# Transposing attention probabilities on VectorE instead of TensorE in a hybrid decoder layer

## The chip, the cores and the metric

The kernel runs on all 8 cores of one Trainium2 chip, the same program on each with its own tokens. The metric is the device time in microseconds of the slowest core. Each core has TensorE (matrix multiply, out of SBUF into PSUM), VectorE (DVE in the profile), ScalarE (ACT), GpSimd (POOL), SyncE (SP, which only issues transfers here) and 16 DMA engines. The engines run their own instruction streams and meet at semaphores.

## The reference

One step of a decoder layer for 1024 prompt tokens and 8 x 8 sample tokens, model width 1024, all float32. In short:

```python
h = rmsnorm(x, g_mix);  z = h @ w_in
u, q, k, v, gl = split(z)                        # 512, 512, 128, 128, 2 x 1024 columns
a = pool_mix(u)                                  # trailing means over 2, 4, 8, 16 rows, minus the row, times w_pool_grp
# attention: 8 heads of 64, 2 key heads; 128-query blocks see their own and the previous 128 keys
s = q @ k.T * 0.125, masked;  p = softmax(concat(s, sink))[..., :-1]
o = p @ v
ga, gb = sigmoid(gl)
x = x + (ga * (a @ w_branch_pool) + gb * (o @ w_branch_attn)) @ w_out
x = x + conv_ffn(rmsnorm(x, g_ffn))              # up 2 x 2816, causal conv of width 3, silu gate, down
y = rmsnorm(x, g_final)
```

The keys, values, pooling rows and convolution rows that the next step needs are outputs too.

## The kernel before

Each core takes one block of 128 prompt tokens and one sample of 8 tokens; with the 2 rows before the block that the convolution needs that makes 138 columns ("own"), and 128 more columns ahead give the previous keys. Activations lie transposed, channels on the 128 partitions and tokens along the free dimension. All weights come as tiles of 128 x 128. Eight tiles are a "unit" (one output block of 128 channels), two units a pair of 1 MB; SP loads the pairs in order of use into a ring of 11 slots, each as soon as TensorE is done with what lay there (`units_done`).

TensorE's order is written out by hand: k and v, the four q, the four u (pooling input) with the score matmuls between them, then 16 gate units `gate0` to `gate15`. The rest of the attention is set between the gates, so that the softmax on the other engines runs beside gate matmuls:

- after gate6: the transposes of `xprob` (`turn_xprob`, L392), the probabilities of the sample tokens and the two extra rows
- after gate7: the transposes of `prob` (`turn_prob`, L400): 2 key heads x 2 key blocks x 4 query heads, 16 transposes of 128 x 128 into four PSUM banks; then the two pooling matmuls `mix0` and `mix1` (`mix_pool`, L409)
- after gate9: `attend_x` (L420); after gate10: `attend` (L427), the product of `probT` with the values

After gate15 come the branch units, which need `oT` and `aT`, then out, up and down, 231 us into the span.

VectorE's order is fixed too. It ends the softmax with the division of `prob` (L677), one instruction for each key head v, 128 queries on the partitions and 4 x 256 keys along the free dimension. Then it copies the transposed `xprob` out of PSUM (L681, L682), the four tiles of `probT` (L686), reads mix0 and mix1 into `aT` with two instructions each (L691), and copies the attention's results into `oT` (L697, L703). L703 writes partitions 0 to 63 with its first instruction and 64 to 127 with its second.

PSUM sets a tie between the two orders. The entries k, v, q, u, gate0 to gate7, mix0, mix1, gate8 to gate15 take three banks in turn (entry number modulo 3), and `start_acc` (L307) makes TensorE wait until the entry three places earlier has been read. mix0 is entry 18 and mix1 entry 19, both read by VectorE (L691); gate9 is entry 21 and gate10 entry 22. So gate9 waits for VectorE's read of mix0 and gate10 for that of mix1; the other gates wait for ScalarE, which reads the gates (L526).

POOL computes the pooling sums (L812 to L819), of which mix0 needs the result `d`.

Of the kernel before, what the change touches and what calls it, by code (L numbers as in the profile page):

```python
# [12 lines left out]
P = 128  # L13
D = 1024
KD = D // P
# [7 lines left out]
COLS = FAR + OWN  # L23
# [13 lines left out]
NKV = 2  # L37
NQ = 4
WIN = 128
SCALE = HD ** -0.5  # L40
MASKED = -1e30
KEYS = FAR + HP + BLOCK
NEAR = slice(HP, HP + WIN)
SMALL = DEC_T + HP
XKEYS = WIN + WIN + SMALL
XROWS = HD + NQ * EXTRA
# [31 lines left out]
SCORES = 4  # L78
# [46 lines left out]
def hybrid_layer(nc, x, weights, vectors, tables, pool_w, pool_state, conv_state, cache_k, cache_v,  # L125
                 y_out, u_out, k_out, v_out, cache_k_out, cache_v_out, tail_out):
    with ExitStack() as ctx:
# [8 lines left out]
        def tile(name, shape, at=None, dt=F32):  # L136

            if at is None:
                at = free_at[0]
                free_at[0] += size(shape)  # L140
                assert free_at[0] <= nc.sbuf_usable_end, (name, free_at[0], nc.sbuf_usable_end)
            return nc.alloc_sbuf_tensor_at(name, [P] + shape, dt, offset=at)

        def overlay(at, shapes):
            tiles = []
            for name, shape, *dt in shapes:
                tiles.append(tile(name, shape, at, *dt))
                at += size(shape)
            return tiles, at
# [10 lines left out]
        ident, ones = tile("ident", [P]), tile("ones", [P])  # L160
# [16 lines left out]

        early_at = free_at[0]
        early, end = overlay(early_at, [
            ("sqx", [KD, COLS]), ("prob", [NKV, NQ, 2 * WIN]), ("probT", [NKV, 2, NQ * WIN]), ("vtok", [3, P]),  # L180
            ("xprob", [XKEYS]), ("xprobT", [3, P]), ("qx", [P]), ("ks", [SMALL]), ("vs", [SMALL]),
            ("sum2", [NG, U_EXT]), ("sum4", [NG, U_EXT]), ("table", [N_TABLE]),
            ("big", [NKV * NQ]), ("minus", [NKV * NQ]), ("psum", [NKV * NQ]), ("esink", [NKV * NQ]), ("prec", [NKV * NQ]),
# [6 lines left out]
        PS = ctx.enter_context(nc.psum_tensor("PS", [P, 8, 512], F32))  # L190

        def sem(name):
            return ctx.enter_context(nc.semaphore(name))
# [9 lines left out]
        units_done, mix_full, down_full = sem("units_done"), sem("mix_full"), sem("down_full")  # L203
        ssq_full, vtok_full, xscores_full, scores_full = (sem("ssq_full"), sem("vtok_full"), sem("xscores_full"),
                                                          sem("scores_full"))
        xturn_full, turn_full, xo_full, o_full = sem("xturn_full"), sem("turn_full"), sem("xo_full"), sem("o_full")

        y_added = sem("y_added")
        free = {"dve": sem("read_by_dve"), "act": sem("read_by_act"), "y": y_added}
# [5 lines left out]
        xprob_done, prob_done, xturned, turned, xo_done, o_done = (sem("xprob_done"), sem("prob_done"), sem("xturned"),  # L215
                                                                   sem("turned"), sem("xo_done"), sem("o_done"))
# [79 lines left out]
        def _(pe):  # L296
            def weight(tile_no):

                pair, n = divmod(tile_no, 16)
                if pair == 0:  # L300
                    if n % 4 == 0:
                        pe.wait_ge(w_first[n // 4], 16)
                elif n == 0:
                    pe.wait_ge(w_in[pair % RING], landed(2 * pair))
                return ring[:, pair % RING, n, :]
# [36 lines left out]
            for n in range(KD):  # L342
                x_ready(n)
                first, last = n == 0, n == KD - 1
                ins = pe.matmul(keys, weight(2 * n), xg[:, n, :], start=first, stop=last)  # L345
                if last:
                    ins.then_inc(units_done, 1)
                ins = pe.matmul(values, weight(2 * n + 1), xg[:, n, :], start=first, stop=last)
# [6 lines left out]
            def project_u(g):  # L355
                unit(U_U + g, start_acc(f"u{g}")[:, 0:COLS - U_FIRST], lambda n: xg[:, n, U_FIRST:COLS])
# [12 lines left out]
            pe.transpose(PS[:, AUX, P:2 * P], vT[:, HP + WIN:KEYS], ident[:, :])  # L369
            pe.transpose(PS[0:SMALL, AUX, 2 * P:3 * P], vs[:, :], ident[:, :]).then_inc(vtok_full, 1)  # L370
            project_u(0)
# [3 lines left out]
            for c in range(NQ):  # L375
                for v in range(NKV):
                    rows = slice(v * HD, (v + 1) * HD)
                    ins = pe.matmul(PS[:, SCORES + 2 * v + c // 2, (c % 2) * 2 * WIN:(c % 2 + 1) * 2 * WIN],  # L378
                                    qT[rows, c, MAIN], kT[rows, HP:KEYS], start=True, stop=True)
# [5 lines left out]
            pe.wait_ge(cache_in, 32)  # L385
            pe.matmul(PS[:, AUX, 0:WIN], qx[:, :], kT[:, NEAR], start=True, stop=True)
            pe.matmul(PS[:, AUX, WIN:2 * WIN], qx[:, :], ckT[:, :], start=True, stop=True)
# [9 lines left out]
                    ins = pe.transpose(PS[0:keys.stop - keys.start, AUX, n * P:(n + 1) * P], xprob[:, keys], ident[:, :])  # L397
                ins.then_inc(xturn_full, 1)

            def turn_prob():  # L400
                pe.wait_ge(prob_done, NKV)
                for v in range(NKV):
                    for kt in range(2):
                        for c in range(NQ):
                            ins = pe.transpose(PS[:, SCORES + 2 * v + kt, c * P:(c + 1) * P],  # L405
                                               prob[:, v, c, kt * WIN:(kt + 1) * WIN], ident[:, :])
                        ins.then_inc(turn_full, 1)

            def mix_pool(n):  # L409

                out = start_acc(f"mix{n}")
                if n == 0:
                    pe.wait_ge(d_done, 1)
                    pe.wait_ge(pool_in, 32)
                for i in range(2):
                    g = 2 * n + i
                    ins = pe.matmul(out[:, i * OWN:(i + 1) * OWN], wgrp[:, g, :], d[:, g, :], start=True, stop=True)  # L417
                ins.then_inc(mix_full, 1)

            def attend_x():  # L420
                pe.wait_ge(xturned, 1)
                pe.matmul(PS[:, AUX, 0:P], vtok[:, 0, :], xprobT[:, 0, :], start=True, stop=False)
                pe.matmul(PS[:, AUX, 0:P], cv[:, :], xprobT[:, 1, :], start=False, stop=False)
                pe.matmul(PS[:, AUX, 0:P], vtok[0:SMALL, 2, :], xprobT[0:SMALL, 2, :], start=False, stop=True)\
                    .then_inc(xo_full, 1)

            def attend():  # L427
                pe.wait_ge(turned, 2 * NKV)
                for kt in range(2):
                    for v in range(NKV):  # L430
                        rows = slice(v * HD, (v + 1) * HD)
                        ins = pe.matmul(PS[rows, SCORES + 2 * v, :], vtok[:, kt, rows], probT[:, v, kt, :],  # L432
                                        start=kt == 0, stop=kt == 1)
                ins.then_inc(o_full, 1)


            between = {6: turn_xprob, 7: turn_prob, 9: attend_x, 10: attend}
            for n in range(2 * KD):
                out = start_acc(f"gate{n}")[:, 0:OWN]
                if n == 0:  # L440
# [35 lines left out]
            for i, (m, k) in enumerate(DOWN):  # L476
# [5 lines left out]
                ins = pe.matmul(acc(f"down{m}")[:, 0:TOKENS], w, act[:, k, :], start=k == 0, stop=k == NFF - 1)  # L482
# [86 lines left out]
        def _(dve):  # L569
# [18 lines left out]
            for k in range(KD):  # L588
# [4 lines left out]
                if k >= 3 and k % 2:  # L593

                    n = k // 2
# [35 lines left out]
            dve.tensor_copy(vtok[:, 0:2, :], twice(AUX, P))  # L631
            dve.tensor_copy(vtok[0:SMALL, 2, :], PS[0:SMALL, AUX, 2 * P:3 * P]).then_inc(vtok_done, 1)
            read_u(0)
# [35 lines left out]
            link(dve.tensor_tensor(xstat[:, 2:3], xstat[:, 2:3], xstat[:, 3:4], ALU.add))  # L669
            link(dve.reciprocal(xstat[:, 4:5], xstat[:, 2:3]))  # L670
            dve.tensor_scalar(xprob[:, :], xprob[:, :], xstat[:, 4:5], None, ALU.mult).then_inc(xprob_done, 1)
            for v in range(NKV):
                heads = slice(v * NQ, (v + 1) * NQ)
                dve.wait_ge(exp_done, v + 1)
                link(dve.tensor_tensor(psum[:, heads], psum[:, heads], esink[:, heads], ALU.add))
                link(dve.reciprocal(prec[:, heads], psum[:, heads]))
                dve.tensor_tensor(prob[:, v, :, :], prob[:, v, :, :],  # L677
                                  prec[:, heads].unsqueeze(2).to_broadcast([P, NQ, 2 * WIN]), ALU.mult).then_inc(prob_done, 1)

            dve.wait_ge(xturn_full, 1)  # L680
            dve.tensor_copy(xprobT[:, 0:2, :], twice(AUX, P))  # L681
            dve.tensor_copy(xprobT[0:SMALL, 2, :], PS[0:SMALL, AUX, 2 * P:3 * P]).then_inc(xturned, 1)  # L682
            for v in range(NKV):
                for kt in range(2):
                    dve.wait_ge(turn_full, 2 * v + kt + 1)
                    dve.tensor_copy(probT[:, v, kt, :], PS[:, SCORES + 2 * v + kt, :]).then_inc(turned, 1)  # L686
            for n in range(2):
                dve.wait_ge(mix_full, n + 1)
                for i in range(2):
                    g = 2 * n + i  # L690
                    ins = dve.tensor_scalar(aT[:, g, :], acc(f"mix{n}")[:, i * OWN:(i + 1) * OWN],  # L691
                                            vec[:, V_PSCALE + g:V_PSCALE + g + 1], None, ALU.mult)
                ins.then_inc(free["dve"], 1)
            dve.wait_ge(xo_full, 1)
            for v in range(NKV):
                rows = slice(v * HD, (v + 1) * HD)
                ins = dve.tensor_copy(oT[rows, :, 0:EXTRA],  # L697
                                      PS[rows, AUX, v * HD:v * HD + NQ * EXTRA].rearrange("p (c t) -> p c t", c=NQ))
            ins.then_inc(xo_done, 1)
            dve.wait_ge(o_full, 1)  # L700
            for v in range(NKV):
                rows = slice(v * HD, (v + 1) * HD)
                ins = dve.tensor_copy(oT[rows, :, MAIN], PS[rows, SCORES + 2 * v, :].rearrange("p (c t) -> p c t", c=NQ))  # L703
# [170 lines left out]
def shape_tables(core):  # L874
# [12 lines left out]
    for v in range(NKV):  # L887
        for c in range(NQ):
            for t in range(EXTRA):
# [4 lines left out]
                else:  # L894
                    query = first - HP + t - DEC_T
                    row[0:WIN] = np.where(sees(query, token[NEAR]), 0.0, MASKED)
                    row[2 * WIN + DEC_T:] = np.where(sees(query, token[0:HP]), 0.0, MASKED)
# [101 lines left out]
```

## Time and profile before

| | us |
|---|---|
| median of 3 runs (239.25 to 242.6) | 240.59 |
| the profiled execution, whole | 240.13 |
| its span on the slowest core, core 6 | 238.3 |
| spans of the eight cores | 235.5 to 238.3 |
| TensorE busy on core 6 | 224.4 (94%) |
| VectorE busy on core 6 | 88.4 (37%) |

The profile is that of the slowest core. Times in it are counted from the start of the span; the execution's own time is 1.8 us longer than the span. A float32 matmul counts as two instructions (x16 is a unit of eight), a transpose as one. The granted clock is given as a share of TensorE's full speed: 1.00 is 2.4 GHz and 0.50 is 1.2 GHz.

### The profile page before, as it was taken

The page shows a single profiled execution, that of the slowest core. Times are in us where ns is not written, and L with a number is a line of the kernel's source. Part 1 is how long each engine was busy: PE and PEld are TensorE (multiplying, and loading weights), DVE is VectorE, ACT ScalarE, POOL GpSimd, SP SyncE. Part 2 cuts the span into 40 slices and gives each one's busy share as a digit, 9 for nine tenths or more (in the row PEclk, how much of TensorE's full clock was granted, in tenths as well). Part 3 has the DMA queues.
Part 4 walks back from the last instruction along what each step waited for, and adds up shares of the span by engine and source line. Part 5 has one row for each costly group of instructions (what it writes and reads, how often), then busy time and mean ns, then how long its engine had stood idle before and what let it go on. Part 6 is the DMA issues. An engine that isn't in the chain of part 4 may idle for free.

```text
span 238.3 us, 4400 instructions; the slowest of 8 cores (235.5 to 238.3 us)
## 1 busy us (share of the span) xinstructions
PE 224.4 (94%) x1818; PEld 218.7 (92%) x1818; DVE 88.4 (37%) x304; ACT 56.0 (23%) x136; POOL 30.8 (13%) x74
## 2 busy tenths in 40 slices
PE   6667999999999999999999999999999999999990
PEld 5556989999979999999999999999999999999980
DVE  1420639905120343112464554646556461000013
ACT  3230203710001000223542332424233251000010
POOL 0000540781000000442000000000000022111110
PEclk9799999999999999999999999999999999999996
DMA  6999999999999999999999999988988870000002
GB/s 128 245 307 322 311 269 299 331 321 308 332 337 318 326 337 345 330 340 330 329 329 340 322 340 298 297 285 272 309 250 285 269 268 0 3 0 3 0 0 95
DMA packets 10675, 60.34 MB, mean 253 GB/s; under 512 B 1504, under 2 KB 2416, under 8 KB 3872
## 3 DMA queue, kind: packets, MB, share of 16 engines
q1 hardware_dynamic: 10080, 58.92, 77.6%
q0 software_dynamic: 288, 0.84, 0.9%
q8 instruction: 14, 0.23, 0.4%
q10 hardware_dynamic: 288, 0.31, 0.4%
q14 instruction: 5, 0.04, 0.1%
HBM read 58.66 MB, written 1.40 MB: 252 GB/s over the span
## 4 chain that ended last, share of the span: by engine, by line
PE 84%; DMA 6%; DVE 3%; ACT 3%; SPq 2%; issue 0%; DVEq 0%
PE PS L329 63%; PE PS L482 17%; DMA ring<-weights 6%; ACT prob L520 2%; SPq L270 1%; PE PS L378 1%; PE PS L432 1%; PE PS L405 1%; SPq L269 1%; ACT L526 1%; DVE big L647 0%; DVE prob L640 0%; DVE yg L768 0%; PE PS L417 0%; PE PS L490 0%
## 5 line engine op out<-in xcount | busy, mean ns | idle before, releaser
L329 PE MATMUL PS<-h2g,ring 128*128 128x138 f32 x704 | 83.4, 280 | 0.0
L329 PEld LDWEIGHTS PS<-h2g,ring 128*128 128x128 f32 x704 | 83.2, 189 | 0.0
L482 PE MATMUL PS<-act,ring 128*128 128x136 f32 x352 | 40.9, 279 | 0.0
L482 PEld LDWEIGHTS PS<-act,ring 128*128 128x128 f32 x352 | 40.8, 190 | 0.0
L543 ACT ACTIVATE conv<-ext,vec 128x138 f32<-128x138 f32 x44 | 19.7, 495 | 52.1 <-DVE ext L725 52.1
L329 PEld LDWEIGHTS PS<-hn,ring 128*128 128x128 f32 x256 | 30.6, 189 | 1.3 <-issue 0.8
L329 PE MATMUL PS<-hn,ring 128*128 128x138 f32 x256 | 31.5, 281 | 0.2 <-ACT gates L526 0.2
L737 DVE SCALAR_TENSOR_TENSOR conv<-ext,vec,conv 128x138 f32<-128x138 f32 x88 | 27.8, 358 | 0.8
L329 PE MATMUL PS<-xg,ring 128*128 128x138 f32 (+1 forms) x128 | 17.0, 288 | 1.6 <-DMA ring<-weights 1.6
L724 DVE TENSOR_TENSOR ext<-PS,inv 128x138 f32<-128x138 f32 x22 | 6.6, 302 | 32.0 <-PE PS L329 32.0
L329 PEld LDWEIGHTS PS<-xg,ring 128*128 128x128 f32 x128 | 16.2, 189 | 2.5 <-DMA ring<-weights 2.1
L329 PE MATMUL PS<-mixed,ring 128*128 128x138 f32 x128 | 15.3, 280 | 0.0
L329 PEld LDWEIGHTS PS<-mixed,ring 128*128 128x128 f32 x128 | 15.2, 189 | 0.0
L762 DVE TENSOR_TENSOR y<-PS,x 128x8 f32<-128x8 f32 x8 | 1.3, 167 | 34.3 <-PE PS L482 34.3
L849 POOL COPY tails<-ext 128x44 f32<-128x44 f32 x2 | 0.5, 266 | 82.2 <-DVE ext L725 82.2
L526 ACT ACTIVATE gates<-PS 128x138 f32<-128x138 f32 x16 | 4.4, 286 | 27.3 <-PE PS L329 27.2
L345 PE MATMUL PS<-xg,ring 128*128 128x266 f32 x16 | 5.9, 458 | 4.8 <-DMA ring<-weights 4.8
L712 DVE TENSOR_TENSOR branch<-PS,gates 128x276 f32<-128x276 f32 x8 | 3.6, 446 | 17.9 <-PE PS L329 17.9
L563 ACT ACTIVATE yg<-y,vec 128x138 f32<-128x138 f32 x8 | 3.3, 408 | 28.6 <-DVE y L763 28.6
L533 ACT ACTIVATE h2g<-x,vec 128x138 f32<-128x138 f32 x8 | 3.3, 410 | 27.4 <-DVE x L719 27.4
L345 PEld LDWEIGHTS PS<-xg,ring 128*128 128x128 f32 x16 | 3.4, 222 | 6.2 <-issue 5.5
L329 PE MATMUL PS<-aT,ring 128*128 128x138 f32 x64 | 8.8, 280 | 0.0
(136 smaller groups left out, 177.7 us busy)
## 6 DMA issues: line engine op xcount, KB each, us to landing
ring<-weights SPq DMA_DIRECT2D x53, 1024.0 KB, 17.8
xT<-x SPq DMA_DIRECT2D x4, 266.0 KB, 7.1
ring<-weights SPq DMA_DIRECT2D x4, 256.0 KB, 7.8
u<-uext POOLq DMA_DIRECT2D x1, 336.0 KB, 8.5
table<-tables SPq DMA_DIRECT2D x1, 297.0 KB, 15.8
wgrp<-pool_w SPq DMA_DIRECT2D x1, 256.0 KB, 18.2
y<-yg SPq DMA_DIRECT2D x1, 192.0 KB, 1.9
y<-yg ACTq DMA_DIRECT2D x1, 192.0 KB, 2.2
```

The lines of the kernel that those rows point to most:

```text
L269: sp.dma_start(xT[:, 2 * n:2 * n + 2, :], x[:, 2 * n:2 * n + 2, :]).then_inc(x_in[n], 16)
L329: ins = pe.matmul(out, w, row(n), start=n == 0, stop=n == count - 1)
L345: ins = pe.matmul(keys, weight(2 * n), xg[:, n, :], start=first, stop=last)
L482: ins = pe.matmul(acc(f"down{m}")[:, 0:TOKENS], w, act[:, k, :], start=k == 0, stop=k == NFF - 1)
L520: a.activation(prob[:, v, c, :], prob[:, v, c, :], ACT.Exp, bias=minus[:, h:h + 1], accum_out=psum[:, h:h + 1])
L526: a.activation(gates[:, n // KD, n % KD, :], acc(f"gate{n}")[:, 0:OWN], ACT.Sigmoid)\
L533: a.activation(h2g[:, m, :], x2[:, m, :], ACT.Copy, scale=gain).then_inc(h2g_done, 1)
L543: a.activation(conv[:, j % 2, val, :], ext[:, j, val, CSTATE:EXT], ACT.Identity, bias=conv_vec[:, 3, val, j:j + 1], scale=conv_vec[:, 2, v ...
L563: a.activation(yg[:, m, :], y2[:, m, :], ACT.Copy, scale=vec[:, V_GFIN + m:V_GFIN + m + 1]).then_inc(yg_done, 1)
L712: dve.tensor_tensor(branch[:, m % 2, :, :], acc(f"branch{m}")[:, 0:2 * OWN].rearrange("p (a n) -> p a n", a=2), gates[:, :, m, :], ALU.mul ...
L724: dve.tensor_tensor(ext[:, j, 0, CSTATE:EXT], acc(f"up{j}")[:, 0:OWN], inv[:, 0:OWN], ALU.mult)
L737: ins = dve.scalar_tensor_tensor(rows, ext[:, j, val, tap:tap + OWN], conv_vec[:, tap, val, j:j + 1], rows, ALU.mult, ALU.add)
```

## The change

The 16 transposes on TensorE, their four copies and the semaphore `turn_full` between them are gone. VectorE transposes `prob` straight from SBUF to `probT` in SBUF, in blocks of 32 x 32: for each key head v, 16 instructions, one for each pair of a 32-partition group i of the queries and a group j of the keys. Each reads 32 partitions with 8 blocks of 32 columns (4 heads x 2 key halves) and writes 32 partitions with 8 blocks of 32. The output's partition group j changes with every instruction. `probT` is laid out as head, then key half, so `attend` reads four runs of 128 columns in place of one of 512. The first 16 stand ahead of the copies of `xprobT` in VectorE's order, the second 16 between these and the reads of mix0 and mix1. `attend` waits for all 32.

```diff
-            ("sqx", [KD, COLS]), ("prob", [NKV, NQ, 2 * WIN]), ("probT", [NKV, 2, NQ * WIN]), ("vtok", [3, P]),
+            ("sqx", [KD, COLS]), ("prob", [NKV, NQ, 2 * WIN]), ("probT", [NKV, NQ, 2 * WIN]), ("vtok", [3, P]),
...
-            def turn_prob():
-                pe.wait_ge(prob_done, NKV)
-                for v in range(NKV):
-                    for kt in range(2):
-                        for c in range(NQ):
-                            ins = pe.transpose(PS[:, SCORES + 2 * v + kt, c * P:(c + 1) * P],
-                                               prob[:, v, c, kt * WIN:(kt + 1) * WIN], ident[:, :])
-                        ins.then_inc(turn_full, 1)
...
-                pe.wait_ge(turned, 2 * NKV)
+                pe.wait_ge(turned, NKV * QUADS * QUADS)
...
-                        ins = pe.matmul(PS[rows, SCORES + 2 * v, :], vtok[:, kt, rows], probT[:, v, kt, :],
+                        ins = pe.matmul(PS[rows, SCORES + 2 * v, :], vtok[:, kt, rows], probT[:, v, :, kt * WIN:(kt + 1) * WIN],
...
-            between = {6: turn_xprob, 7: turn_prob, 9: attend_x, 10: attend}
+            between = {6: turn_xprob, 9: attend_x, 10: attend}
...
+            def turn_prob(v):
+                dve.wait_ge(prob_done, v + 1)
+                blocks = prob[:, v, :, :].rearrange("p c (t n) -> p (c t) n", t=2)
+                turned_blocks = probT[:, v, :, :].rearrange("p c (t n) -> p (c t) n", t=2)
+                for i in range(QUADS):
+                    for j in range(QUADS):
+                        own, other = slice(i * QUAD, (i + 1) * QUAD), slice(j * QUAD, (j + 1) * QUAD)
+                        dve.transpose(turned_blocks[other, :, own], blocks[own, :, other]).then_inc(turned, 1)
...
+            turn_prob(0)
             dve.wait_ge(xturn_full, 1)
             dve.tensor_copy(xprobT[:, 0:2, :], twice(AUX, P))
             dve.tensor_copy(xprobT[0:SMALL, 2, :], PS[0:SMALL, AUX, 2 * P:3 * P]).then_inc(xturned, 1)
-            for v in range(NKV):
-                for kt in range(2):
-                    dve.wait_ge(turn_full, 2 * v + kt + 1)
-                    dve.tensor_copy(probT[:, v, kt, :], PS[:, SCORES + 2 * v + kt, :]).then_inc(turned, 1)
+            turn_prob(1)
```

VectorE from the last division of `prob` to the reads of the mix banks, before:

```order
L677 TENSOR_TENSOR prob<-prob,prec 128x1024 [waits dve_step]
L681 COPY xprobT<-PS 128x256 [waits xturn_full]
L682 COPY xprobT<-PS 10x128
L686 COPY probT<-PS 128x512 [waits turn_full] x4
L691 TENSOR_SCALAR aT<-PS,vec 128x138 [waits mix_full]
L691 TENSOR_SCALAR aT<-PS,vec 128x138
```

And of the change (whose line numbers differ by a few):

```order
L680 TENSOR_TENSOR prob<-prob,prec 128x1024 [waits dve_step]
L673 STREAM_TRANSPOSE probT<-prob 32x8x32 [waits prob_done]
L673 STREAM_TRANSPOSE probT<-prob 32x8x32 x15
L685 COPY xprobT<-PS 128x256 [waits xturn_full]
L686 COPY xprobT<-PS 10x128
L673 STREAM_TRANSPOSE probT<-prob 32x8x32 [waits prob_done]
L673 STREAM_TRANSPOSE probT<-prob 32x8x32 x15
L692 TENSOR_SCALAR aT<-PS,vec 128x138 [waits mix_full]
L692 TENSOR_SCALAR aT<-PS,vec 128x138
```

The reads of the mix banks into `aT` now stand behind 32 transposes, where they stood behind four copies.

TensorE from gate7 (the first two rows) to gate9 (the last two), before:

```order
L329 MATMUL PS<-hn,ring 128x138 [waits read_by_act]
L329 MATMUL PS<-hn,ring 128x138 x7
L405 MATMUL PS<-ident,prob 128x128 [waits prob_done]
L405 MATMUL PS<-ident,prob 128x128 x15
L417 MATMUL PS<-d,wgrp 128x138 [waits pool_in,d_done,read_by_act]
L417 MATMUL PS<-d,wgrp 128x138
L417 MATMUL PS<-d,wgrp 128x138 [waits read_by_act]
L417 MATMUL PS<-d,wgrp 128x138
L329 MATMUL PS<-hn,ring 128x138 [waits w_in9,read_by_act]
L329 MATMUL PS<-hn,ring 128x138 x7
L329 MATMUL PS<-hn,ring 128x138 [waits read_by_dve]
L329 MATMUL PS<-hn,ring 128x138 x7
```

And of the change:

```order
L331 MATMUL PS<-hn,ring 128x138 [waits read_by_act]
L331 MATMUL PS<-hn,ring 128x138 x7
L410 MATMUL PS<-d,wgrp 128x138 [waits pool_in,d_done,read_by_act]
L410 MATMUL PS<-d,wgrp 128x138
L410 MATMUL PS<-d,wgrp 128x138 [waits read_by_act]
L410 MATMUL PS<-d,wgrp 128x138
L331 MATMUL PS<-hn,ring 128x138 [waits w_in9,read_by_act]
L331 MATMUL PS<-hn,ring 128x138 x7
L331 MATMUL PS<-hn,ring 128x138 [waits read_by_dve]
L331 MATMUL PS<-hn,ring 128x138 x7
```

The transposes have left; gate9 keeps its wait for VectorE (`read_by_dve`), which counts the read of mix0.

## Rows read from the trace of the kernel before

**Rows 1.** The page: span, and the shares of the chain that ended last.

```profile
span 238.3 us, 4400 instructions; the slowest of 8 cores (235.5 to 238.3 us)
PE 84%; DMA 6%; DVE 3%; ACT 3%; SPq 2%; issue 0%; DVEq 0%
```

**Rows 2.** The chain in order of time: start us, us, what.

```profile
54.33 1.89 PE PS L329 x16
56.22 1.75 PE PS L405 x16
57.97 0.94 PE PS L417 x8
58.91 3.77 PE PS L329 x32
...
65.63 1.87 PE PS L432 x8
```

**Rows 3.** VectorE's timeline: start us, us, operation, count, idle time before it.

```profile
46.34 1.52 DVE L677 TENSOR_TENSOR prob<-prob,prec 128x1024 f32<-128x1024 f32 x1
54.37 0.42 DVE L681 COPY xprobT<-PS 128x256 f32<-128x256 f32 x1 [6.51 <-PE PS L397]
54.71 0.27 DVE L682 COPY xprobT<-PS 10x128 f32<-10x128 f32 x1
56.70 2.48 DVE L686 COPY probT<-PS 128x512 f32<-128x512 f32 x4 [1.72 <-PE PS L405]
59.10 1.16 DVE L691 TENSOR_SCALAR aT<-PS,vec 128x138 f32<-128x138 f32 x4
...
67.55 1.39 DVE L703 COPY oT<-PS 64x512 f32<-64x512 f32 x2 [3.56 <-PE PS L432]
```

**Rows 4.** VectorE's groups, 20 to 75 us: count, busy us, mean ns, idle before.

```profile
L686 DVE COPY probT<-PS 128x512 f32<-128x512 f32 x4 | 2.5, 684 | 1.7 <-PE PS L405 1.7
...
L703 DVE COPY oT<-PS 64x512 f32<-64x512 f32 x2 | 1.4, 688 | 3.6 <-PE PS L432 3.6
L691 DVE TENSOR_SCALAR aT<-PS,vec 128x138 f32<-128x138 f32 x4 | 1.2, 352 | 0.0
...
L681 DVE COPY xprobT<-PS 128x256 f32<-128x256 f32 x1 | 0.4, 425 | 6.5 <-PE PS L397 6.5
```

**Rows 5.** TensorE's timeline at the start, the two longest waits for weights.

```profile
7.79 0.69 PE L345 MATMUL PS<-xg,ring 128*128 128x266 f32 x2 [2.94 <-DMA ring<-weights]
...
16.99 0.69 PE L345 MATMUL PS<-xg,ring 128*128 128x266 f32 x2 [1.89 <-DMA ring<-weights]
```

**Rows 6.** Stretches on core 6: busy time by engine, granted clock, DMA share, GB/s.

```profile
8.00:9.00 1.00, 1.00 (x5) 0.86 (x5) 0.61 (x2) 0.61 (x1) 0.00 (x0) 0.91 1.14 215
9.00:12.00 3.00, 3.00 (x8) 2.25 (x8) 2.04 (x5) 0.68 (x2) 0.00 (x0) 0.50 0.94 237
12.00:13.00 1.00, 1.00 (x6) 0.79 (x5) 0.00 (x0) 0.00 (x0) 0.00 (x0) 0.88 1.00 341
20.00:231.00 211.00, 210.17 (x1764) 207.46 (x1765) 80.49 (x282) 49.65 (x126) 30.41 (x69) 1.00 0.81 261
```

**Rows 7.** Cores 3 and 5: TensorE's wait for weights, the stretch 8 to 15.

```profile
PE PS L345 <- DMA ring<-weights: 4.1, 1, 4.1
8.00:15.00 7.00, 6.09 (x14) 4.73 (x15) 4.34 (x10) 3.43 (x5) 0.00 (x0) 0.51 1.00 334
...
PE PS L345 <- DMA ring<-weights: 4.3, 1, 4.3
8.00:15.00 7.00, 5.84 (x18) 4.71 (x19) 4.40 (x10) 3.43 (x5) 0.00 (x0) 1.00 1.03 346
```

**Rows 8.** POOL's timeline in the same stretch, and VectorE's L677 beside it.

```profile
44.59 0.32 POOL L815 TENSOR_SCALAR sum<-sum 128x153 f32<-128x153 f32 x1
45.00 1.08 POOL L817 TENSOR_TENSOR sum<-sum,table 128x18 f32<-128x18 f32 x1
...
49.22 0.22 POOL L817 TENSOR_TENSOR sum<-sum,table 128x18 f32<-128x18 f32 x1
...
53.50 0.63 POOL L819 TENSOR_TENSOR d<-sum,uext 128x8 f32<-128x8 f32 x2
...
44.77 1.22 DVE L677 TENSOR_TENSOR prob<-prob,prec 128x1024 f32<-128x1024 f32 x1
```

More of the change, by code:

```diff
@@ L43 @@
 NEAR = slice(HP, HP + WIN)
+QUAD = 32
+QUADS = P // QUAD
 SMALL = DEC_T + HP
@@ L205, in hybrid_layer @@
                                                           sem("scores_full"))
-        xturn_full, turn_full, xo_full, o_full = sem("xturn_full"), sem("turn_full"), sem("xo_full"), sem("o_full")
+        xturn_full, xo_full, o_full = sem("xturn_full"), sem("xo_full"), sem("o_full")
         y_added = sem("y_added")
```

## The prediction

> **What bounds the kernel now.** I read the page first, then the chain of waits in order of time, then VectorE's timeline in the same stretch, then the groups of VectorE's instructions for the prices, and last TensorE's clock. The page puts 84% of the chain that ended last on TensorE and 3% on VectorE [rows 1]. Over 20 to 231 us TensorE is busy 210.17 of 211 us at the full granted clock [rows 6]. So a microsecond taken from or added to TensorE's own sequence there reaches the end whole, and work of VectorE costs something only where TensorE waits for it. Weights are no cover or threat for a later TensorE: the ring is filled ahead, and no DMA is issued, moved or removed by this change.
>
> The place is 54 to 68 us [rows 2]: gate7 ends at 56.22, the 16 transposes of L405 take 1.75, mix0 and mix1 take 0.94 (L417), gate8 and gate9 take 3.77 (1.885 each, so gate9 starts at 60.80), then attend_x and gate10 follow and the attention itself (L432). VectorE has finished the probabilities at 46.34 + 1.52 = 47.86 and then idles 6.51 us until TensorE has transposed xprob; it copies xprobT, then the four probT tiles (2.48 us), and only then reads mix0 and mix1 into aT, from 59.10 [rows 3]. That last piece matters: gate9 writes the PSUM bank that mix0 had (entry 21 and entry 18, modulo 3), so TensorE waits there for VectorE's read of mix0, and at gate10 for that of mix1. Before, mix0 is read at 59.10 + 0.62 = 59.72 (the 0.62 is worked out below), 1.08 us ahead of gate9.
>
> **Part 1: what TensorE loses.** 16 transposes, 1.75 us on the chain [rows 2]. Without them mix0 would start at 56.22, gate8 at 57.16 and gate9 be wanted at 59.05. mix0 needs POOL's d, done at 53.50 + 0.63 = 54.13 [rows 8], 2.1 us ahead; if that cover went, the wait would move from gate9 to mix0, at the same price. Gain: 1.75 us. The four copies of probT (2.48 us) and their waits for TensorE also go, all on VectorE beside TensorE's work.
>
> **Part 2: what VectorE gains in work.** 32 transposes, each of 32 partitions and 256 elements per partition (8 blocks of 32). No row of before has such an instruction, so I bound it. A copy of 256 elements takes 425 ns and one of 512 takes 684 ns [rows 4], so 1.01 ns per element and a fixed part of 0.17 us.
> - Lower end: instructions overlap. The four copies of L686 take 2.48 together, so they start (2.48 - 0.684) / 3 = 0.60 apart, 0.085 less than each lasts. For 256 elements that is 0.34 us.
> - Middle: they don't overlap. The two copies of L703, the first into partitions 0 to 63, the second into 64 to 127, take 1.39 at 688 ns each: 0.70 apart, 0.014 more than one lasts [rows 3, 4]. For 256 elements that is 0.44 us.
> - Upper end: a transpose streams at half the rate of a copy, 256 x 1.01 ns more: 0.425 + 0.26 + 0.014 = 0.70 us.
>
> I take 0.44, since L703 is the nearest row: like it, each transpose writes other partitions than the one before it.
>
> The Trainium skill has a rule on this (VectorE: DVE Perf Modes, "Two Vector instructions with no wait between them"): an instruction whose output starts in another group of 32 partitions than the last output is held until all earlier ones have finished. L703 against L686 agrees, 0.70 against 0.60. By that rule all transposes but the first of each half are held, and the time is that of 0.44; without it, that of 0.34, the first rival. The same page ("The three transpose paths") lists 311 ns for a VectorE transpose of 128 x 128 in bf16; an estimate from it, with 128 more elements at 1.01 ns, is 0.44 too.
>
> **Part 3: where that lands.** On VectorE, in its order: the first 16 run in the idle stretch, 47.86 + 16 x 0.44 = 54.90, just past the 54.37 at which xprobT could be copied. The two copies of xprobT take 0.61 (54.37 to 54.71 + 0.27), to 55.51; attend_x, wanted after gate9, is not held up. The second 16: 55.51 + 7.04 = 62.55. Then aT: four instructions in 1.16 at 352 ns, so 0.27 apart, and mix0 is read after two, 0.27 + 0.352 = 0.62, at 63.17. gate9, ready at 59.05, starts at 63.17 instead of 60.80: **+2.37 us**, with TensorE idle for 4.12. mix1 is read 0.54 later, during gate9; attend's own wait for the transposes is over by 62.55 and costs nothing. Behind it, VectorE's oT copies still have the five gates 11 to 15 (five times 1.885) before branch0 asks for them, and ACT and POOL wait for nothing of VectorE's here. Nothing later on TensorE has a wait that could swallow the delay [rows 6].
>
> **Part 4: the clock.** An idle TensorE lost its clock in this trace. After the wait of 2.94 us that ended at 7.79 [rows 5] the granted clock fell to 0.50, that is from 2.4 to 1.2 GHz, for 0.18 + 3 + 0.24 = 3.4 us [rows 6], though TensorE was working again by then; 1.7 us of work were lost. After the wait of 1.89 us it stayed. On core 3 the wait was 4.1 us and the clock was down for nearly 7 us; core 5 waited 4.3 us and kept its clock [rows 7]. So for an idle stretch of 4.12 us I expect one fall with three chances in four, price 1.7 us, once or twice. Bounds: 0 and 3.4. I take **+1.7 us**.
>
> **Sum.** 2.37 + 1.71 = +4.1 us on the profiled execution's 240.13: **244.2 us**. That execution lies 0.46 below the median of the runs shown, 240.59.
>
> **Rivals.**
> 1. The transposes overlap, 0.34 us each. The first half is done at 53.30, VectorE waits for 54.37, copies until 54.98, ends the second half at 60.42 and has read mix0 at 61.04: +0.24, idle 1.99, and a wait of 1.89 left the clock up [rows 5]. 240.13 + 0.24 = 240.4. For it: L686 overlaps. Against it: L703, which changes partitions, doesn't. The point between a gain and a loss is 0.325 us each ((60.80 - 0.62 - 54.98) / 16). Chance 0.14.
> 2. Same stall, but the clock holds, as on core 5: 240.13 + 2.4 = 242.5. Chance 0.16.
> 3. All hidden: the gain of 1.75 is kept, 238.4. It needs 0.22 us each ((59.05 - 0.62 - 54.98) / 16), less than the 256 x 1.01 ns that the stream alone takes in the copies. Chance 0.04.
> 4. Clearly slower: VectorE streams a 4-byte transpose at half the rate of a copy, 0.70 us each. First half to 59.06, copies to 59.67, second half to 70.87, mix0 read at 71.49: +10.7, with the clock +12.4, 252.5. It decides from about 0.46 us each on: there the sum passes 2% (4.8 us). For it: a transpose has to gather 32 rows before it can write one, which no row of before shows the price of. Against it: nothing in the rows. Chance 0.12.
> 5. VectorE and POOL shut each other out. POOL works on the pooling sums until 54.13 [rows 8], just where the first 16 transposes go. It happened here: an 18-element instruction of L817 took 1.08 us beside VectorE's L677, against 0.22 at 49.22. Against it: L677 reads two tensors, a transpose one; POOL's L815, which reads one, took its usual 0.32 beside the same L677. In the worst case the first half waits 6.3 us, in the middle 3.1: 240.13 + 2.37 + 3.1 + 1.71 = 247.3. Chance 0.09.
>
> **How the numbers follow.** The forecast has 0.45. Its own range is 243.5 (0.42 us each) to 246.5 (0.46, two spells at the low clock). The range over the cases reaches from rival 1 down a little, 240.0, to 248.5, past rival 5's middle; rivals 3 and 4 are left out, with 0.16, and the rest of the 0.2 is the upper part of rival 5. What a measurement of this kernel can tell from no change is about 2%, 4.8 us. Faster by that is beyond any case, since only 1.75 us are removed: 0.02. Slower by that: rivals 4 and 5 (0.21) and the part of the forecast with a second low spell or over 0.46 us each (0.17): 0.38. Within: 0.60.
>
> **What would show it.** The step of the price: 32 transposes 0.44 apart in VectorE's timeline, 0.34 for rival 1, 0.70 for rival 4; with POOL's instructions at their old length, or stretched (rival 5). The step of the place: TensorE idle once for about 4 us ahead of gate9, released by VectorE's read of mix0 and not by the transposes themselves; gate9 at 63.2 on a core where gate3 starts at 46.2. The step of the clock: a stretch at 0.50 that begins about when gate9 does, and none elsewhere past 20 us. The step of the gain: no gap between gate7 and mix0. The forecast is wrong if the transposes stream faster than a copy, if TensorE waits at another place first, or if some later wait gives the delay back; that last would need an idle stretch between 68 and 231 us that before doesn't have.

## The result and the profile after

| | us |
|---|---|
| the change, median of 6 runs (245.28 to 246.78) | 246.31 |
| before, median of 6 runs (238.28 to 242.6) | 239.39 |
| ratio, with its 95% interval | 1.0273 (1.024 to 1.0307) |
| forecast, and its range | 244.2 (240.0 to 248.5) |

The change made the kernel slower, by about 6.5 us (the ratio times 239.4; the medians of the table are 6.9 apart); the forecast was +4.1. The time lies inside the range, but on the other side of 2% than the likeliest case. All ratios here leave out the executions in which some cores ran in a slower state, at a lower clock.

The page of the change, on its slowest core (core 7): span, what the engines did, and the chain that ended last, to be read beside [rows 1].

```profile
span 243.5 us, 4396 instructions; the slowest of 8 cores (240.4 to 243.5 us)
PE 226.7 (93%) x1802; PEld 220.1 (90%) x1802; DVE 99.8 (41%) x332; ACT 56.0 (23%) x136; POOL 30.8 (13%) x74
PE 79%; DVE 12%; DMA 5%; SPq 2%; issue 1%; ACT 0%; DVEq 0%
```

VectorE's share of the chain went from 3% to 12%, TensorE's fell from 84% to 79%. TensorE has 16 instructions fewer, yet more busy time (226.7 against 224.4): the same matmuls took longer somewhere.

TensorE's longest wait on this core, and its timeline from gate3 to gate9 (start us, us, operation, count, idle time before it), beside [rows 2]:

```profile
PE PS L331 <- DVE aT L692: 5.0, 1, 5.0
...
46.00 7.81 PE L331 MATMUL PS<-hn,ring 128*128 128x138 f32 x64 [0.16 <-ACT gates L519]
...
55.87 1.10 PE L410 MATMUL PS<-d,wgrp 128*128 128x138 f32 x8
56.82 2.05 PE L331 MATMUL PS<-hn,ring 128*128 128x138 f32 x16
63.88 4.05 PE L331 MATMUL PS<-hn,ring 128*128 128x138 f32 x16 [5.02 <-DVE aT L692]
```

gate9 is the last row. It waits 5.02 us for VectorE's read of mix0 into `aT`, then takes 4.05 us, where gate8, the row above it, takes 2.05. gate9 starts 17.88 us after gate3 does at 46.00. In before, where gate3 is this row, that was 60.80 - 46.19 = 14.61:

```profile
46.19 7.81 PE L329 MATMUL PS<-hn,ring 128*128 128x138 f32 x64 [0.17 <-ACT gates L526]
```

The wait, less what the removed transposes gave back, costs 3.27 us.

VectorE's timeline in the same stretch, to be read beside [rows 3]:

```profile
46.16 1.52 DVE L680 TENSOR_TENSOR prob<-prob,prec 128x1024 f32<-128x1024 f32 x1
47.61 7.44 DVE L673 STREAM_TRANSPOSE probT<-prob 32x256 f32<-32x256 f32 x16
55.08 0.42 DVE L685 COPY xprobT<-PS 128x256 f32<-128x256 f32 x1
55.42 0.27 DVE L686 COPY xprobT<-PS 10x128 f32<-10x128 f32 x1
55.72 7.45 DVE L673 STREAM_TRANSPOSE probT<-prob 32x256 f32<-32x256 f32 x16
63.20 1.17 DVE L692 TENSOR_SCALAR aT<-PS,vec 128x138 f32<-128x138 f32 x4
```

There is no idle time in it: the reads of the mix banks start at 63.20 because two halves of 7.44 us stand ahead of them. The group row of the transposes (count, busy us, mean ns, idle before):

```profile
L673 DVE STREAM_TRANSPOSE probT<-prob 32x256 f32<-32x256 f32 x32 | 13.9, 436 | 1.0
```

One takes 436 ns, and they start (7.44 - 0.436) / 15 = 0.467 us apart.

The clock on core 7, on core 6 and on core 3 (stretch, busy time by engine, granted clock, DMA share, GB/s; the clock is the third number from the end):

```profile
60.00:64.00 4.00, 0.12 (x1) 0.12 (x1) 3.78 (x10) 0.00 (x0) 0.00 (x0) 0.65 1.05 351
64.00:68.00 4.00, 4.00 (x18) 4.00 (x19) 0.37 (x2) 0.03 (x1) 0.00 (x0) 0.50 0.97 324
...
60.00:64.00 4.00, 2.73 (x12) 2.74 (x13) 1.68 (x6) 0.00 (x0) 0.00 (x0) 0.64 0.95 289
64.00:68.00 4.00, 4.00 (x30) 3.62 (x31) 0.39 (x2) 0.30 (x2) 0.00 (x0) 0.93 1.01 340
...
60.00:64.00 4.00, 3.13 (x13) 3.13 (x14) 1.32 (x5) 0.00 (x0) 0.00 (x0) 0.50 0.98 299
64.00:68.00 4.00, 4.00 (x18) 3.55 (x17) 0.40 (x2) 0.28 (x1) 0.00 (x0) 0.50 0.97 350
68.00:72.00 4.00, 4.00 (x19) 2.57 (x18) 0.00 (x0) 0.29 (x1) 0.00 (x0) 0.75 1.02 313
```

A mean of 0.65 over 4 us is 2.8 us at the half clock. So it was down for 6.8 us on core 7 (2.8 + 4.0), for 3.4 on core 6 (2.9 + 0.6) and for about 10 on core 3, which has another 0.2 before 60. It fell on all eight cores; in before the clock was 1.00 throughout this stretch, on all eight, and gate8 and gate9 together took 3.77 us there.

What that cost is read from the chains of core 7, core 6 and core 3 (start us, us, what): from the start of gate9 to the end of attend.

```profile
63.88 4.05 PE PS L331 x16
...
70.98 1.87 PE PS L425 x8
...
61.27 3.74 PE PS L331 x16
...
67.95 1.87 PE PS L425 x8
...
60.87 4.05 PE PS L331 x16
...
70.30 1.87 PE PS L425 x8
```

On core 7 that is 72.85 - 63.88 = 8.97 us, against 67.50 - 60.80 = 6.70 in before [rows 2]: 2.3 us. It is 1.9 on core 6 and 4.6 on core 3. attend itself takes 1.87 us as before: the four runs that it reads from `probT` cost nothing.

These two terms, 3.27 + 2.3 = 5.6 us, account for the two profiled executions: their spans are 243.5 and 238.3, 5.2 apart, and on core 7 gate3 starts 0.2 earlier. But the profiled execution of the change is the fastest of its six, so the other 1.3 to 1.7 us, by the ratio or the medians, lie in executions without a trace.

### The profile page after: what moved, and what is told of

It reads as the page before. It is cut to its first block, busy times and chain, and to the rows that moved or that the text cites. A ratio compares the mean times of both kernels' runs of the same rounds, so it can differ in the third digit from the quotient of the medians.

```text
span 243.5 us, 4396 instructions; the slowest of 8 cores (240.4 to 243.5 us)
## 1 busy us (share of the span) xinstructions
PE 226.7 (93%) x1802; PEld 220.1 (90%) x1802; DVE 99.8 (41%) x332; ACT 56.0 (23%) x136; POOL 30.8 (13%) x74
## 4 chain that ended last, share of the span: by engine, by line
PE 79%; DVE 12%; DMA 5%; SPq 2%; issue 1%; ACT 0%; DVEq 0%
PE PS L331 58%; PE PS L475 17%; DVE probT L673 6%; DMA ring<-weights 5%; DVE prob L680 1%; SPq L272 1%; DVE big L640 1%; PE PS L347 1%; PE PS L380 1%; PE PS L425 1%; PE PS L350 1%; SPq L271 1%; DVE psum L678 1%; DVE uext L596 0%; DVE prob L633 0%
## 5 line engine op out<-in xcount | busy, mean ns | idle before, releaser
L331 PE MATMUL PS<-hn,ring 128*128 128x138 f32 x256 | 33.6, 292 | 5.2 <-DVE aT L692 5.0
L331 PEld LDWEIGHTS PS<-hn,ring 128*128 128x128 f32 x256 | 32.4, 198 | 6.5 <-DVE aT L692 5.2
L331 PEld LDWEIGHTS PS<-xg,ring 128*128 128x128 f32 x128 | 16.4, 190 | 0.9 <-issue 0.3
L673 DVE STREAM_TRANSPOSE probT<-prob 32x256 f32<-32x256 f32 x32 | 13.9, 436 | 1.0
L347 PE MATMUL PS<-xg,ring 128*128 128x266 f32 x16 | 7.1, 536 | 4.5 <-DMA ring<-weights 4.5
L347 PEld LDWEIGHTS PS<-xg,ring 128*128 128x128 f32 x16 | 3.7, 252 | 6.2 <-issue 5.6
```

The costliest lines, as they stand in the source:

```text
L331: ins = pe.matmul(out, w, row(n), start=n == 0, stop=n == count - 1)
L673: dve.transpose(turned_blocks[other, :, own], blocks[own, :, other]).then_inc(turned, 1)
```

## The experiments

In all of them the theory is that the loss has one place: gate9 waits for VectorE's read of mix0, which stands behind the transposes, and the clock falls because TensorE waits so long. The next four kernels ran together with before on one chip, in five rounds.

**The reads of mix0 and mix1 ahead of the second half.**

```diff
-            turn_prob(1)
             for n in range(2):
                 dve.wait_ge(mix_full, n + 1)
...
                 ins.then_inc(free["dve"], 1)
+            turn_prob(1)
```

> The 32 transposes stay on VectorE, but its reads of mix0 and mix1 stand ahead of the second 16. Theory (the delay comes from the place: mix0's read stands behind the transposes, and gate9 waits for it): VectorE ends the first half and the xprobT copies as in the change, reads mix0 about 0.6 us after TensorE has made it, and gate9 waits for nothing. The second half then ends about 7.5 us after the reads, and attend waits for it some 1.5 us; the clock stays at 1.00. Against before that is -1.75 + 1.5, about -0.3 us: 239.1 where before has 239.4, a ratio of 0.999. Rival (VectorE's added work itself is the cost, wherever it stands): TensorE loses about the same 5 us ahead of attend, clock included, and the ratio stays near 1.02.

Measured: ratio 0.9991 (0.9957 to 1.0026). TensorE's and VectorE's timeline around attend, and the clock:

```profile
55.62 3.94 PE L331 MATMUL PS<-hn,ring 128*128 128x138 f32 x32
...
63.93 1.94 PE L425 MATMUL PS<-probT,vtok 128*64 128x512 f32 x8 [1.43 <-DVE probT L673]
...
55.35 1.17 DVE L691 TENSOR_SCALAR aT<-PS,vec 128x138 f32<-128x138 f32 x4 [0.86 <-PE PS L410]
56.43 7.44 DVE L673 STREAM_TRANSPOSE probT<-prob 32x256 f32<-32x256 f32 x16
...
60.00:64.00 4.00, 2.57 (x20) 2.24 (x22) 3.72 (x10) 0.29 (x1) 0.00 (x0) 1.00 1.01 324
```

gate8 and gate9 run without a gap (the 3.94 us row), VectorE now waits for the mix matmuls and not TensorE for VectorE, and the only wait left in this stretch is attend's, 1.43 us for the last transpose. The clock stayed at 1.00 on all eight cores. The 32 transposes are all still there, in the same 7.44 us a half. So the loss is that of their place; the rival falls.

**The same, with attend after gate12.**

```diff
-            between = {6: turn_xprob, 9: attend_x, 10: attend}
+            between = {6: turn_xprob, 9: attend_x, 12: attend}
```

> As the run before, and attend moves from after gate10 to after gate12. Theory (place): two gates more, 3.8 us, cover the 1.5 us, TensorE waits nowhere between gate3 and the end, and the whole 1.75 us of the 16 transposes is gained: 237.6 where before has 239.4, ratio 0.993. Rival (something else in the change costs TensorE time, such as the four runs that attend reads, or contention for SBUF): the ratio stays at 1.00 or above with no wait in the trace.

Measured: ratio 0.9923 (0.9897 to 0.9949), 1.8 us faster than before. TensorE's waits on the slowest core, all of them:

```profile
PE PS L347 <- DMA ring<-weights: 4.8, 3, 2.7
PE PS L341 <- DVE eps L579: 1.1, 1, 1.1
PE PS L483 <- ACT sq L555: 0.6, 1, 0.6
PE PS L331 <- ACT gates L519: 0.2, 1, 0.2
```

None is for VectorE's transposes or reads. The gain agrees with the whole 1.75 us of the removed transposes (the interval is 1.2 to 2.5 us). It is less than 2%, but the interval lies clear of 1: this version beats before, and the change by more.

**Half of it: the first key head on VectorE, the second on TensorE** (8 transposes after gate7, written as in before).

```diff
+            def turn_second():
+                pe.wait_ge(prob_done, NKV)
...
-            between = {6: turn_xprob, 9: attend_x, 10: attend}
+            between = {6: turn_xprob, 7: turn_second, 9: attend_x, 10: attend}
...
-            turn_prob(1)
+            for kt in range(2):
+                dve.wait_ge(turn_full, kt + 1)
+                dve.tensor_copy(probT[:, 1, :, kt * WIN:(kt + 1) * WIN],
+                                PS[:, SCORES + 2 + kt, :].rearrange("p (c n) -> p c n", c=NQ)).then_inc(turned, 1)
```

> Only the first 16 transposes stay on VectorE; the second key head goes back to TensorE (8 transposes after gate7) and two copies out of PSUM. Theory (place): the first half lies in VectorE's idle stretch; it ends about 1 us after xprobT could be copied, which nobody waits for; the two copies and the reads of mix0 are done ahead of gate9. TensorE saves 8 x 0.109 = 0.87 us: 238.5 where before has 239.4, ratio 0.996, no wait at gate9. Rival (any transposes on VectorE delay the chain): a wait at gate9 of some us and a ratio above 1.005.

Measured: ratio 0.9966 (0.9935 to 0.9997). VectorE's read of mix0 and TensorE's gate8 and gate9:

```profile
56.69 3.93 PE L331 MATMUL PS<-hn,ring 128*128 128x138 f32 x32
...
56.83 1.17 DVE L703 TENSOR_SCALAR aT<-PS,vec 128x138 f32<-128x138 f32 x4
```

The gates run without a gap. All but about 1 us of the first half fits into the stretch in which VectorE idled in before, and 0.8 us are gained. The interval only just excludes no change.

**TensorE kept busy in the wait.**

```diff
+                if n == 8:
+                    for _ in range(20):
+                        pe.matmul(PS[:, SCORES + 1, 0:P], ones[:, :], ones[:, :], start=True, stop=True)
```

> The change, with 20 matmuls of ones on ones (128 columns) put between gate8 and gate9 into a PSUM bank that nobody reads: about 4.4 us of TensorE work inside its idle 5.0 us, which adds nothing to the result. Theory (the idle stretch costs twice, by itself and by the fall of the clock after it): gate9 starts when it did in the change, but the clock stays at 1.00, gate9 takes 1.9 us in place of 3.7 to 4.05, and the run is 2 to 2.5 us faster than the change: ratio to before 1.014 to 1.017. Rival (the clock's fall costs nothing here, all of the loss is the wait): as the change, 1.027.

Measured: ratio 1.0169 (1.0126 to 1.0212). gate3 to gate6 (the first row), the filling matmuls, gate9, and the clock after it:

```profile
46.14 7.82 PE L332 MATMUL PS<-hn,ring 128*128 128x138 f32 x64 [0.16 <-ACT gates L523]
...
58.84 4.63 PE L441 MATMUL PS<-ones 128*128 128x128 f32 x40
64.02 2.15 PE L332 MATMUL PS<-hn,ring 128*128 128x138 f32 x16 [0.55 <-DVE aT L696]
...
64.00:68.00 4.00, 3.98 (x30) 3.75 (x31) 0.89 (x4) 0.29 (x1) 0.00 (x0) 1.00 1.01 344
```

gate9 starts 64.02 - 46.14 = 17.88 us after gate3, to the hundredth as in the change, but the clock stays (on all eight cores) and gate9 takes 2.15 us. The two ratios, of this kernel and of the change, differ by about 1% of 239.5, 2.5 us, as much as the trace of the change shows behind the wait. But they were not measured side by side, and a second measurement of the change (the last experiment) has 1.0227, with an interval that overlaps this one. So the cost of the clock is shown by gate9's row and only fits the times; that the kernel as a whole was faster for its added work is likely, not shown.

**Why 0.467 us: three variants of the transposes.** These ran for their traces, on another chip, with too few executions for a ratio: 249.71, 245.10 and 246.48 us in the order below, where before had 242.53. First, each transpose cut into two that read and write the same partitions:

```diff
-                        dve.transpose(turned_blocks[other, :, own], blocks[own, :, other]).then_inc(turned, 1)
+                        for part in (slice(0, NQ), slice(NQ, 2 * NQ)):
+                            dve.transpose(turned_blocks[other, part, own], blocks[own, part, other]).then_inc(turned, 1)
```

> Each of the 32 transposes of the change is cut into two of 4 blocks (32 partitions x 128 elements), which read and write the same groups of 32 partitions. In the change the transposes start 0.467 us apart and last 0.436. Theory (a transpose waits for the one before it to end because it writes other partitions): the second of a pair starts before the first has ended, some 0.085 us early, the first of the next pair does not. With 0.30 us for one of 128 elements a pair takes about 0.22 + 0.33 = 0.55 us, so 16 pairs 8.8. Rival (transposes never overlap): 2 x 0.33 = 0.66 us a pair, 10.6 for 16. The run as a whole is slower than the change by about 2 x the growth of a half, 3 to 6 us.

The chain (start us, us, what, two transposes in a row of it) and the group row:

```profile
48.65 0.49 DVE probT L674 x2
49.17 0.50 DVE probT L674 x2
...
L674 DVE STREAM_TRANSPOSE probT<-prob 32x128 f32<-32x128 f32 x64 | 15.9, 281 | 1.0
```

Two transposes of 281 ns are over in 0.49, so the second starts 0.07 us before the first ends; the next pair starts 0.03 after. A pair takes 8.41 / 16 = 0.53 us, near the 0.55 of the theory. Transposes do overlap where the partitions stay. The growth of the run was forecast too high: a half took 0.97 us more than the 7.44 of the change and TensorE's wait 1.9 more (6.9 in place of 5.0), where 3 to 6 us had been expected of the run.

Second, the increments:

```diff
-                        dve.transpose(turned_blocks[other, :, own], blocks[own, :, other]).then_inc(turned, 1)
+                        ins = dve.transpose(turned_blocks[other, :, own], blocks[own, :, other])
+                ins.then_inc(turned, 1)
```

> Only the last transpose of each half raises the semaphore, so 2 increments stand in place of 32. The change showed 0.03 us between the end of one transpose and the start of the next. Theory (that gap belongs to the wait for other partitions): the transposes still start 0.467 apart, a half still lasts 7.44. Rival (the gap is the price of the increment): 0.44 apart, a half takes 7.0, and the run is 0.9 us faster than the change.

```profile
45.54 7.17 DVE L673 STREAM_TRANSPOSE probT<-prob 32x256 f32<-32x256 f32 x16
```

Between the two: (7.17 - 0.436) / 15 = 0.449 us apart, where 0.467 and 0.44 were named. The increment has 0.018 of the 0.031 us gap; the rest is about the 0.014 that L703 showed. TensorE's wait fell from 5.0 to 4.5 us; one execution cannot tell whether the run gained the 0.9 us.

Third, the loops swapped, so that the input's partitions change every time and the output's every fourth:

```diff
-                for i in range(QUADS):
-                    for j in range(QUADS):
+                for j in range(QUADS):
+                    for i in range(QUADS):
```

> The two loops over partition groups are swapped: the transposes read another group of 32 partitions each time and write the same group four times running. Theory (a change of the input's partitions holds an instruction as a change of the output's does): 0.467 us apart, a half 7.44 as in the change. Rival (only the output counts): three of four overlap, 0.37 apart, a half takes about 6.2 us, and the wait ahead of gate9 falls from 5.0 to about 2.5.

```profile
48.69 7.44 DVE L673 STREAM_TRANSPOSE probT<-prob 32x256 f32<-32x256 f32 x16
```

7.44 us, as in the change, and TensorE's wait is 5.0 again: a change of the input's partitions is enough to hold a transpose.

**The change again, and a wait without transposes.** Both ran together on another chip, in five rounds. In the second, before keeps its transposes on TensorE, and VectorE gets other work ahead of its read of mix0, the four multiplications below and a fifth into `h2g`:

```diff
                 dve.wait_ge(mix_full, n + 1)
+                if n == 0:
+                    for v, unused in enumerate((sqx[:, 0:4, 0:256], sqx[:, 4:8, 0:256], xg[:, 0:4, 0:256], xg[:, 4:8, 0:256])):
+                        dve.tensor_tensor(unused, prob[:, v % 2, :, :], prob[:, v % 2, :, :], ALU.mult)
...
```

> The change itself once more, on the chip of the next run, for its price beside the same runs of before. In the traces gate9 starts 3.27 us later than in before, and the stretch from there to the end of attend grows by 1.7 to 4.6 us by the clock, 2.25 in the middle: +5.5 us, a ratio of 1.023. If the 6.5 us (1.027) measured first hold, about a microsecond lies outside that stretch.

> Before, with its transposes on TensorE, but with five multiplications of 1024 elements on VectorE (results unread, about 1.15 us each) put ahead of its read of mix0. Theory (the loss is that of a TensorE kept waiting at gate9, whatever VectorE does meanwhile): mix0 is read 5.8 us later than in before, gate9 waits about 4.7 us, the clock falls to 0.50 for 3.4 to 10 us, and the run costs 4.7 + 2.25 = 7 us: ratio 1.029. Rival (part of the change's loss belongs to the transposes themselves, by contention or by the clock falling for another reason): gate9 waits as said, but the clock stays, or falls for no more than 3.4 us, and the ratio is 1.020 or less.

Measured: the change 1.0227 (1.0175 to 1.0278), the wait alone 1.0264 (1.0206 to 1.0322). Of the wait alone, VectorE's work, TensorE's gate9, and the clock:

```profile
59.58 2.35 DVE L691 TENSOR_TENSOR sqx<-prob 128x1024 f32<-128x1024 f32 x2
...
65.94 4.05 PE L329 MATMUL PS<-hn,ring 128*128 128x138 f32 x16 [4.65 <-DVE aT L697]
...
64.00:68.00 4.00, 2.06 (x9) 2.07 (x10) 2.42 (x6) 0.00 (x0) 0.00 (x0) 0.50 0.97 322
```

With no transpose on VectorE the same picture comes up: gate9 waits 4.65 us, runs at the half clock for the same 4.05, and the run loses about as much as the change does (the intervals overlap). The clock fell on all eight cores. The rival, that part of the loss belongs to the transposes themselves, asked for 1.020 or less and falls. The second measurement of the change lies at the 1.023 that the trace's 3.27 + 2.25 us make. The first, 1.0273, was a microsecond above it; the two intervals overlap, and whether that microsecond is more than the spread between measurements stays open. One core can lose 2.3 us more than another by the clock (core 3 and core 7 above), and the slowest of eight sets the time; that this is the microsecond is not shown.

## Why the prediction was right, and where it was not

- **What TensorE loses** (1.75 us): right. mix0 follows gate7 at once, and the experiment in which TensorE does not wait for VectorE gained 1.8 us.
- **The price of a transpose**: the row it was taken from was the right one, the size was low. 0.44 us from start to start was forecast, 0.467 measured: 0.011 because one lasts 436 ns and not 425, 0.018 because each raises a semaphore, which the first of the two copies of L703 does not. A half took 7.44 us in place of 7.04. The Trainium skill's rule that was cited (VectorE: DVE Perf Modes, "Two Vector instructions with no wait between them") agrees with these traces: overlap of 0.07 us where the partitions stay, none where the output's change, and none where the input's change, which that section also names.
- **The place**: right in kind. The wait is at gate9, released by the read of mix0; attend's own wait is hidden behind it. The wait was 5.02 us where 4.12 was forecast, the delay 3.27 where 2.37. Of these 0.9 us the 32 transposes, at 0.027 each, are 0.86.
- **The clock**: right in kind, low in size and in chance. One fall, with three chances in four, for 1.7 us was the forecast; all eight cores lost the clock, for 3.4, 6.8 or 10 us, and TensorE lost 1.9, 2.3 or 4.6 behind the wait on the three cores shown. The price was taken from one core with one short spell [rows 6]; core 3 of before had shown the longer kind [rows 7], and the slowest of eight cores is the one that counts. The case for a clock that holds was also misread: core 5 of before has a granted clock of 1.00 in its row [rows 7], but its matmuls after the wait of 4.31 us took 1.09 us a pair, and 0.61 from 13.38 on.

```profile
9.16 1.23 PE L345 MATMUL PS<-xg,ring 128*128 128x266 f32 x2 [4.31 <-DMA ring<-weights]
10.18 1.09 PE L348 MATMUL PS<-xg,ring 128*128 128x266 f32 x2
...
13.38 0.61 PE L348 MATMUL PS<-xg,ring 128*128 128x266 f32 x2
```

  On core 6 the same pair takes 1.09 us where the granted clock reads 0.50, and 0.61 where it reads 1.00. So core 5 ran at the half clock too, and so did every core of before after its first long wait for weights, of 1.9 to 4.3 us; on cores 2, 4 and 5 the clock in the row misses it. Read from the lengths of the matmuls, the fall had no example against it after a wait of more than 2 us. Rival 1's "left the clock up" at 1.89 us has one: core 2 waited 1.93 us and was then slow.
- **The sum**: 3.27 + 2.3 = 5.6 us in the trace against 4.1. The likeliest value was put at 1.7%, inside the 2% that count as no change, and that was the wrong side: 0.60 was given to no change and 0.38 to slower. What happened is the part of the forecast that had 0.17, over 0.46 us each or a second spell at the low clock; both came. That 246.31 lies inside even the forecast's own 243.5 to 246.5 is in part luck: the sum starts from a profiled execution of before, 240.13, that is 0.7 above the median of six.
- **The rivals**: the overlapping transposes and the hidden ones (1, 3) fall with 0.467 us, the held clock (2) with the eight falls, the half rate (4) with 436 ns, though the 0.46 us from which rival 4 said that the sum passes 2% was reached without it. POOL (5) fell too, as its rows beside the transposes show; they read as those of before [rows 8]. The first 16 transposes, beside POOL's work, took 7.44 us and the second 16, without it, 7.45. Two of POOL's rows:

```profile
49.05 0.22 POOL L818 TENSOR_TENSOR sum<-sum,table 128x18 f32<-128x18 f32 x1
...
53.33 0.63 POOL L820 TENSOR_TENSOR d<-sum,uext 128x8 f32<-128x8 f32 x2
```

## What to carry to other kernels

Work moved to an idle engine is free only if nothing that a busy engine waits for stands behind it in that engine's order: here the same 32 instructions cost 5.5 to 6.5 us ahead of a PSUM read of 0.6 us, and with the read put first and their consumer two gates later they gave 1.8 us. When a forecast contains an idle TensorE of several microseconds, price the work behind it at the half clock as well, on the slowest of all cores and not on one. Check a granted clock against the lengths of the matmuls beside it. Count an instruction's price from start to start, with its semaphore increment and with the change of partitions.

## What the runs showed of the hardware

- A float32 transpose of 32 partitions and 256 elements takes VectorE 436 ns, about as long as a copy of 256 elements out of PSUM (425), and POOL's instructions beside it kept their lengths of before (0.22 and 0.63 us).
- A semaphore increment on each of 16 short VectorE instructions cost 0.018 us apiece (0.467 against 0.449 from start to start).
- On cores 2, 4 and 5 of before the granted clock reads 1.00 in a stretch in which matmul pairs take 1.09 us, as they do on core 6 at 0.50.
- After a wait of 4.4 to 5.0 us the granted clock fell to 0.50 on all eight cores of the change, and on all eight after the 4.6 to 4.7 us of the wait alone; with the wait of 1.4 us it stayed at 1.00 on all eight, and so it did where matmuls of no use filled the wait. On core 7 the clock was already down for 2.7 us of the wait, so that part of the spell cost nothing.
